# Attention scores between the last value units, another order of logits and first expert units, in a two-layer encoder trunk

**Profiler page.** One profiled execution on the slowest core, in us unless ns is written; L12 is line 12 of the kernel. 1 busy time (PEld: TensorE's weight loads), 2 busy tenths in 40 slices (PEclk: granted clock), 3 DMA queues, 4 the chain that ended last, 5 costly groups with the idle time before them and its releaser, 6 DMA issues.

```text
span 1656.7 us, 22177 instructions
## 1 busy us (share of the span) xinstructions
PE 1566.0 (95%) x8107; PEld 1329.9 (80%) x8107; DVE 1312.7 (79%) x1230; ACT 1059.8 (64%) x1003; POOL 70.1 (4%) x99
## 2 busy tenths in 40 slices
PE   6998889999898688999999999999999999999996
PEld 6987779999696367888888888888888888878875
DVE  4698665665755659889889889889889889889885
ACT  5555354434744557777777777777777777767774
POOL 3062010000000000000000000000000000000000
PEclk9998699999998889999999999999999999999999
DMA  9440267554545027999999999999999989999960
GB/s 302 149 132 28 78 169 250 178 202 158 200 156 177 2 83 261 377 377 354 378 356 321 373 383 356 374 332 346 379 375 358 377 329 354 377 338 341 384 258 26
DMA packets 201691, 445.27 MB, mean 269 GB/s; under 512 B 7182, under 2 KB 29946, under 8 KB 201642
## 3 DMA queue, kind: packets, MB, share of 16 engines
q1 hardware_dynamic: 199434, 437.34, 73.6%
q0 software_dynamic: 2208, 7.27, 1.8%
HBM read 443.51 MB, written 1.08 MB: 268 GB/s over the span
## 4 chain that ended last, share of the span: by engine, by line
PE 83%; DVE 11%; ACT 3%; issue 2%; DMA 1%; SPq 0%; DVEq 0%; POOL 0%; ACTq 0%
PE bank L1881 81%; DVE lo L1131 3%; PE bank L2347 1%; ACT hi L664 1%; DVE kT L1460 1%; DMA raw<-in_e_w_in 1%; DVE x L1194 1%; DVE nmax L1612 1%; DVE xn L1206 1%; DVE sc L1610 0%; PE bank L2246 0%; ACT hT_hi L709 0%; DVE hT_lo L1184 0%; DVE cout L1368 0%; DVE pr L1602 0%
## 5 line engine op out<-in xcount | busy, mean ns | idle before, releaser
L1131 DVE TENSOR_TENSOR lo<-raw,hi 128x2048 fp32r<-128x2048 f32 x415 | 950.1, 2295 | 209.6 <-ACT hi L664 209.2
L664 ACT ACTIVATE hi<-raw 128x2048 fp32r<-128x2048 f32 x415 | 795.6, 1919 | 354.7 <-PE bank L1881 351.5
L1881 PE MATMUL bank<-hi,he_hi 128*128 128x512 f32 x896 | 354.3, 395 | 4.4 <-DVE lo L1131 3.3
L1881 PE MATMUL bank<-hi,he_lo 128*128 128x512 f32 x896 | 349.4, 390 | 0.0
L1881 PE MATMUL bank<-lo,he_hi 128*128 128x512 f32 x896 | 348.9, 389 | 0.0
L1881 PEld LDWEIGHTS bank<-hi,he_hi 128*128 128x128 f32 x896 | 168.3, 188 | 39.3 <-DVE lo L1131 4.8
L1881 PEld LDWEIGHTS bank<-hi,he_lo 128*128 128x128 f32 x896 | 168.1, 188 | 35.8
L1881 PEld LDWEIGHTS bank<-lo,he_hi 128*128 128x128 f32 x896 | 168.4, 188 | 33.5
L1881 PE MATMUL bank<-hT_hi,hi 128*128 128x256 f32 x640 | 182.9, 286 | 1.3 <-DVE hT_lo L1184 1.3
L1881 PE MATMUL bank<-hT_lo,hi 128*128 128x256 f32 x640 | 182.0, 284 | 0.0
L1881 PE MATMUL bank<-hT_hi,lo 128*128 128x256 f32 x640 | 181.8, 284 | 0.0
(11 more groups left out here) (402 smaller groups left out, 1572.6 us busy)
## 6 DMA issues: line engine op xcount, KB each, us to landing
raw<-in_o_w_exp_gate SPq DMA_DIRECT2D x112, 1024.0 KB, 5.3
raw<-in_o_w_exp_up SPq DMA_DIRECT2D x112, 1024.0 KB, 5.3
raw<-in_o_w_exp_down SPq DMA_DIRECT2D x112, 1024.0 KB, 5.0
raw<-in_e_w_in SPq DMA_DIRECT2D x16, 1024.0 KB, 6.7
raw<-in_o_w_qkv SPq DMA_DIRECT2D x12, 1024.0 KB, 5.1
raw<-in_e_w_ffn_gate SPq DMA_DIRECT2D x11, 1024.0 KB, 5.8
raw<-in_e_w_ffn_up SPq DMA_DIRECT2D x11, 1024.0 KB, 5.4
raw<-in_e_w_ffn_down SPq DMA_DIRECT2D x11, 1024.0 KB, 5.6
```

Of the source, the lines that this page charges most:

```text
L664: A(hi[u % SPLIT][:, :], raw[u % RAW][:, :], ACT.Copy).then_inc(S["hi_ready"], 1)
L1131: TT(lo[u % SPLIT][:, :], raw[u % RAW][:, :], hi[u % SPLIT][:, :].bitcast(F32), ALU.subtract).then_inc(S["lo_ready"], 1)
L1881: return pe.matmul(o, l, r, start=first, stop=last, skip_group_check=True)
```

**Old kernel.**

| what | value |
|---|---|
| time, median of 3 runs | 1659.43 us (1659.09 to 1993.88) |
| profiled execution: time / span | 1658.41 us / 1656.7 us |
| PE busy | 1566.0 us (95%) |
| DVE busy | 1312.7 us (79%) |
| ACT busy | 1059.8 us (64%) |
| window 530 to 576 us (attention): PE / DVE / ACT busy | 30.27 / 33.53 / 27.69 us, granted clock 0.80 |
| window 600 to 620 us (router): PE / DVE / ACT busy | 14.92 / 11.71 / 13.22 us, granted clock 0.68 |
| window 620 to 633 us (first expert units): PE / DVE / ACT busy | 8.57 / 10.76 / 7.19 us, granted clock 0.97 |

**Task.**

```python
q_c, k_c, v_c = jnp.split(rmsnorm(x, o_norm_mix_pre) @ o_w_qkv, 3, axis=-1)
# 16 heads of 64; scores over 256 keys with a bias per head and a mask of 16 columns
o_c = neighborhood_attention(heads(q_c), heads(k_c), heads(v_c), o_rpb)
x = x + rmsnorm(o_c @ o_w_out, o_norm_mix_post)
h = rmsnorm(x, o_norm_ffn_pre)
logits = h @ w_router                            # 8 experts
top_val, top_idx = lax.top_k(logits, 2)          # gates: softmax of the two
for e in range(8):
    out = out + gates[..., e:e + 1] * ((silu(h @ w_gate[e]) * (h @ w_up[e])) @ w_down[e])
x = x + rmsnorm(out, o_norm_ffn_post)
# then a gated embedding p is projected and added
```

**Patch.** Head pair 0 is scored between the units of the last value projection, and the split of the output projection's third unit moves behind head 1 on both engines. The split of the turned outputs moves from heads 6, 10 and 14 to 8, 12 and 15. VectorE takes over the first two of the four copies of turned x (`hF`). The second expert unit's split (`ahead(U_MOE + 2)`) moves ahead of the logits' results on both engines. VectorE evacuates the last gathered part before the turned p. ScalarE's wait for the cleared banks and TensorE's read of the number of items move to where they are first needed.

```diff
--- before.py
+++ after.py
@@ -307,7 +307,7 @@
                 "act_step bnb_in cols_copied cols_done comb_done consts conv_done conv_silu cs_hi_done "
                 "diag_ready dt_done dt_mm dt_ready dve_step dxs_done e_done ehi elo "
                 "emul eps_added esilu eturned ff_hi ff_lo ff_mul ff_quarter ff_silu "
-                "first_gated g_done gates_done gath_done geh gel gm_done hF_copied hF_turned lgT_done lgT_copied "
+                "first_gated g_done gates_done gath_done geh gel gm_done hF_first hF_second hF_turned lgT_done lgT_copied "
                 "hT_hi_done hT_lo_done hi_ready ident_ready inverse_a items_ready job_evac job_exp job_mul "
                 "job_pe job_sub l_exp last_comb lg_done lo_ready logs_done mask_done mix_a "
                 "mix_b moe_acc moe_consts moe_init nm_done o_copied o_done oc_done pn_done "
@@ -936,10 +936,11 @@
                     ins = A(vc[:, t, (c - 4) * H:(c - 3) * H], B[2 * (c % 2) + t][:, :], ACT.Copy, scale=rstd[:, t:t + 1])
                 ins.then_inc(S["v_evac"], 1)
 
-            for c in range(6):
+            for c in range(5):
                 ahead(U_QKV + 2 * c + 2 + SPLIT)
-                if c >= 4:
+                if c == 4:
                     v_evac(c)
+            ahead(U_WOUT1 + 2)
             for i in range(C_HEADS + 1):
                 if i < C_HEADS:
                     act.wait_ge(S["nm_done"], i + 1)
@@ -950,6 +951,10 @@
                         ins = A(pr[i % 2][:, t, :], sc[i % 2][:, t, :], ACT.Exp, bias=nmax[:, i, t:t + 1],
                                 accum_out=den[:, t, i:i + 1])
                         ins.then_inc(S["e_done"], 1)
+                    if i == 0:
+                        v_evac(5)
+                if i == 1:
+                    ahead(U_WOUT1 + 3)
                 if i:
                     h = i - 1
                     act.wait_ge(S["pt_done"], h + 1)
@@ -959,8 +964,8 @@
                         act.wait_ge(S["turned" if q % 2 else "oc_done"], 4 * 5 + (q + 1) // 2 if q % 2 else q // 2 + 1)
                     A(prT[h % 4][:, :, :], B[6 + h % 2][:, :].rearrange("p (s t) -> p s t", s=NT),
                       ACT.Copy).then_inc(S["pt_copied"], 1)
-                if i in (6, 10, 14):
-                    turned(5, None, ((i - 6) // 4,))
+                if i in (8, 12, 15):
+                    turned(5, None, (i // 4 - 2 if i < 15 else 2,))
             turned(5, None, (3,))
             ahead(U_MOE)
             def mix1_ready(k):
@@ -972,10 +977,11 @@
             norm(4)
 
 
-            for j in range(4):
+            for j in (2, 3):
                 act.wait_ge(S["hF_turned"], j + 1)
                 A(hF[:, 2 * j:2 * j + 2, :], HF_BANKS[j][:, :].rearrange("p (k t) -> p k t", k=2),
-                  ACT.Copy).then_inc(S["hF_copied"], 1)
+                  ACT.Copy).then_inc(S["hF_second"], 1)
+            ahead(U_MOE + 2)
             act.wait_ge(S["lgT_done"], 1)
             A(lgT[:, :], B[4][0:N_EXPERTS, 0:SEQ], ACT.Copy).then_inc(S["lgT_copied"], 1)
             A(root[:, NT:], ones[:, 0:1], ACT.Exp)
@@ -985,7 +991,6 @@
 
             act.wait_ge(S["top_done"], 1)
             A(r1[:, 1, :, 0:1], r1[:, 0, :, 0:1], ACT.Exp).then_inc(S["top_exp"], 1)
-            ahead(U_MOE + 2)
             p_turned_hi(1)
 
 
@@ -1008,6 +1013,7 @@
             def y_high(i, turns, u=U_MOE - 1):
 
                 used(act, u, turns)
+                act.wait_ge(S["y_clear"], 1)
                 act.wait_ge(S["comb_done"], i + 1)
                 for hf in range(2):
                     ins = A(y_hi[:, hf * H:(hf + 1) * H], B[2 + hf][:, :], ACT.Copy)
@@ -1015,7 +1021,6 @@
 
             gather_evac(1)
             act.wait_ge(S["moe_init"], 1)
-            act.wait_ge(S["y_clear"], 1)
 
             def item(i, turns, k=None, g=None):
 
@@ -1612,20 +1618,27 @@
                 dve.tensor_reduce(nmax[:, h, :], sc[h % 2][:, :, :], AX.X, ALU.max, negate=True).then_inc(S["nm_done"], 1)
                 if h:
                     normalise(h - 1)
-                if h in (6, 10, 14):
-                    turned(5, None, ((h - 6) // 4,))
+                if h == 1:
+                    ahead(U_WOUT1 + 3)
+                if h in (8, 12, 15):
+                    turned(5, None, (h // 4 - 2 if h < 15 else 2,))
             normalise(C_HEADS - 1)
             turned(5, None, (3,))
             ahead(U_MOE)
             post(3, bank_src, lambda: ahead(U_MOE + 1))
 
             add_eps(2 * 4)
+            for j in range(2):
+                dve.wait_ge(S["hF_turned"], j + 1)
+                dve.tensor_copy(hF[:, 2 * j:2 * j + 2, :],
+                                HF_BANKS[j][:, :].rearrange("p (k t) -> p k t", k=2)).then_inc(S["hF_first"], 1)
             inverse_roots(2 * 4)
             dve.wait_ge(gb_in[0], 16 * 3)
             for t, hf in QUARTERS:
                 cols = slice(hf * H, (hf + 1) * H)
                 STT(xn[:, t, cols], x[:, t, cols], rstd[:, t:t + 1], gb[0][:, cols], ALU.mult, ALU.mult) \
                     .then_inc(S["xg_ready"], 1)
+            ahead(U_MOE + 2)
             dve.wait_ge(S["lg_done"], 1)
             for t in range(NT):
                 n = mark(TS(lg[:, t, :], B[5][:, 8 * t:8 * t + 8], rstd[:, t:t + 1], None, ALU.mult))
@@ -1694,9 +1707,8 @@
             link(dve.tensor_reduce(itf[:, 8:11], r3[:, 0, 0, :, :], AX.X, ALU.add))
             dve.tensor_copy(items[0:1, :], itf[0:1, :]).then_inc(S["items_ready"], 1)
             gather_evac(1, (2,))
+            gather_evac(1, (3,))
             p_turned_lo(1)
-            gather_evac(1, (3,))
-            ahead(U_MOE + 2)
             dve.memset(B[2][:, :], 0.0)
             dve.wait_ge(S["pT_lo_done"], 2)
             dve.memset(B[3][:, :], 0.0).then_inc(S["y_clear"], 1)
@@ -2209,6 +2221,17 @@
             turn_raw(4)
 
 
+            def attn_scores(p):
+                if p >= 2:
+
+                    pe.wait_ge(S["nm_done"], 2 * (p - 1))
+                for t in range(NT):
+                    for e in range(2):
+                        r = slice(C_HD * e, C_HD * (e + 1))
+                        ins = mm(B[2 * (p % 2) + e][:, t * SEQ:(t + 1) * SEQ], qcT[r, p, t * P:(t + 1) * P],
+                                 kcT[r, p, :], t == 0, True)
+                ins.then_inc(S["s_done"], 1)
+
             for c in range(6):
                 banks = [B[2 * (c % 2)], B[2 * (c % 2) + 1]]
                 if 2 <= c < 6:
@@ -2224,19 +2247,10 @@
                     ins.then_inc(S["unit_used"], 1)
                     if c == 0 and hf == 0:
                         spread_rstd(2)
-            pe.wait_ge(S["v_evac"], 2)
-
-            def attn_scores(p):
-                if p >= 2:
-
-                    pe.wait_ge(S["nm_done"], 2 * (p - 1))
-                for t in range(NT):
-                    for e in range(2):
-                        r = slice(C_HD * e, C_HD * (e + 1))
-                        ins = mm(B[2 * (p % 2) + e][:, t * SEQ:(t + 1) * SEQ], qcT[r, p, t * P:(t + 1) * P],
-                                 kcT[r, p, :], t == 0, True)
-                ins.then_inc(S["s_done"], 1)
-
+                    if c == 5 and hf == 0:
+
+                        pe.wait_ge(S["v_evac"], 1)
+                        attn_scores(0)
             def attn_turn(h):
                 pe.wait_ge(S["pn_done"], h + 1)
                 if h >= 2:
@@ -2260,7 +2274,7 @@
                                  p % 2 == 0 and s_ == 0, s_ == NT - 1)
                 ins.then_inc(S["turned" if p % 2 else "oc_done"], 1)
 
-            attn_scores(0)
+            pe.wait_ge(S["v_evac"], 2)
             for p in range(C_HEADS // 2 + 1):
                 if p + 1 < C_HEADS // 2:
                     attn_scores(p + 1)
@@ -2275,7 +2289,7 @@
 
 
             def logits(j):
-                pe.wait_ge(S["hF_copied"], j + 1)
+                pe.wait_ge(S["hF_first" if j < 2 else "hF_second"], j % 2 + 1)
                 for kt in (2 * j, 2 * j + 1):
                     ins = mm(B[4][0:N_EXPERTS, 0:SEQ], wr[:, kt, :], hF[:, kt, :], kt == 0, kt == KT - 1)
                 return ins
@@ -2372,8 +2386,6 @@
                     ins.then_inc(S["comb_done"], 1)
 
             gather(1, True)
-            pe.wait_ge(S["items_ready"], 1)
-            n_items = pe.value_load(items[0:1, 12:13], min_val=N_EXPERTS, max_val=MAX_ITEMS)
 
             pe.sem_inc(S["comb_done"], 1)
             pe.wait_ge(S["moe_init"], 1)
@@ -2455,6 +2467,8 @@
             with pe.Fori(0, PAIRS) as j:
                 pair(j * 2, j * (2 * FE_STEPS), j + 1, j + 2, j * 4 + 4)
             item(2 * PAIRS, 2 * PAIRS * FE_STEPS, 0, 1, k=PAIRS + 1, held=4 * PAIRS + 4, swap=1)
+            pe.wait_ge(S["items_ready"], 1)
+            n_items = pe.value_load(items[0:1, 12:13], min_val=N_EXPERTS, max_val=MAX_ITEMS)
             with pe.Fori(2 * PAIRS + 1, n_items) as i:
                 item(i, i * FE_STEPS, 1, 1, k=i - 2, g=i - 2, held=i * 4 - 12)
             combine(n_items + 0, 1, True)
```

**Forecast.** TensorE, busy 95% of the span, sets the end; ahead of the expert stage the order of work on three engines decides. Gains 0.3 + 0.3 + 0.9 + 3.4 = 4.9 us give 1654.5 us, range 1651.0 to 1657.8.

**Effect.** About level: a run takes 0.29% less time than it did.

The changed kernel took 1656.24 us (median of 12 runs, 1652.36 to 1657.25), beside 1660.93 us for the kernel before on the same chip (12 runs). The ratio is 0.9971, with a 95% interval of 0.9962 to 0.9980: 4.8 us less, 3.3 to 6.3. One execution of the kernel before took 1993.88 us, a fifth more than all others, and is left out of the ratio.

The account below looks back on a forecast made before the run.

Parts of the forecast that it names:

- 3.0 of the 3.3 us wait go: First expert units: of TensorE's 3.3 us wait for the third unit's low half, some 3.0 us should go.
- The copy of turned x on VectorE brings 0.9 us: Logits: TensorE waits 1.4 us for ScalarE's first copy; VectorE can copy while waiting for the root, about 0.9 us gained.
- The gather ends 0.4 us earlier: Ahead of the expert units: the 0.68 us subtraction no longer precedes the last gathered low half; gather ends 0.4 us earlier.
- Scores between the value units bring 0.3 us: First attention scores: head 0 scored inside the last value units; third head starts perhaps 0.3 us earlier, no more.
- The moved splits of turned outputs bring 0.3 us: Attention: two of three waits stay; the last, at head 15, overlaps a 0.4 us wait for the exponential; gain 0.3.
- The rival of the forecast: Attention: clock falls during VectorE's deferred split of about 4 us, slower later heads outweigh gains, 1661 us; no separate chance.

**Why the prediction was right in its sum and wrong in two of its steps.**

The forecast was 1654.5 us, 4.9 us less; measured were 4.8 us less (ratio 0.9971, 0.9962 to 0.9980) at 1656.24 us. The absolute time is 1.7 us off, as the forecast started from 1659.43 us for the kernel before, which over 12 executions took 1660.93.

**The main cause is the early split of the second expert unit.** Before, VectorE computed that unit's low half (2.28 us) between the gather and the clearing of two banks, ScalarE waited 4.47 us for the clearing before it loaded its table (1.28 us) and rounded the third unit (1.92), and TensorE, done with two units, waited 3.3 us for the third unit's low half. The change does this split while TensorE computes the logits, and ScalarE waits for the cleared banks only where it reads them. The wait fell to 0.5 us, and the stage from the last gathered low half to the first expert product from 15.08 to 12.33 us. With this split put back and all else of the change kept, the kernel took 1659.69 us, ratio 1.0000 (0.9988 to 1.0011), of which 0.6 us are a wait that the new order of the gather made longer there; with this split alone changed, 1657.05 us, ratio 0.9980 (0.9968 to 0.9992); with the whole router and expert part but the old attention, 1656.17 us, ratio 0.9972 (0.9961 to 0.9983), as fast as the whole change. The early split and the later wait for the cleared banks were moved together in every run. The later wait by itself could hardly have brought more than 1.45 us: so long VectorE stood ready, before, until ScalarE had rounded the unit.

Step by step, as the forecast put it:

- **3.0 of the 3.3 us wait go: right.** 2.8 went. VectorE's small operations leave the rest, as was said: the low half starts at 628.96, 0.25 us after the last of them. The forecast took the wait for all there was to gain. The runs show a second part: in two of the four traces with the late split the granted clock fell to the lower level right behind that wait (0.51 and 0.50 for 3 us), which made this stage 1.6 us longer, and the part behind it 0.8 to 0.9 us longer. None of the four traces with the early split has this. It is no pure loss, though: these two traces had a granted clock of 1.00 in the router stage, where the other two with the late split had 0.50 for 4 us, and that stage (from the last product for the projection's norm to VectorE's use of the logits) took 8.10 and 8.97 us in place of 11.81 and 11.82. Whether the clock behind the wait has a share in the timings was not tested by itself.
- **The copy of turned x on VectorE brings 0.9 us: right.** TensorE's wait fell from 1.4 to 0.5 us. Two traces with the late split and a granted clock of 1.00 at the logits bear it out: the router stage took 8.10 us with the shared copies and 8.97 with ScalarE's. But the forecast put the price of the early split in this stage at nothing: the turned logits were there at 612.57, and VectorE took them at 613.34, because it was still in the low half that had been moved there. Some 0.8 us went that way, and 1.2 us where the logits ran at a granted clock of 1.00 (10.17 us with the early split alone, against 8.97). The stage still became 1.4 us shorter, as the last 12 matmuls of the logits took 3.23 us in place of 4.45, with less of them at the lower clock. This 1.2 us was not forecast and is luck as far as these runs show: with the code of before, the same 12 matmuls took 4.45 us in one trace and 2.76 in another.
- **The gather ends 0.4 us earlier: wrong.** The stage from VectorE's use of the logits to the last gathered low half took 11.19 us before and 11.52 and 11.39 after. The 0.68 us subtraction did leave its place ahead of the last gathered low half, but VectorE then waited 0.40 us for TensorE's product, and only 0.2 us were won: the stage ends 0.73 us after TensorE's last product in place of 0.92. The gather matmuls ran at the lower clock for longer: groups of four matmuls started 0.86 us apart (620.27, 621.13), where before the last groups were 0.48 us apart. TensorE also waited 0.7 us longer for each of two results of VectorE ahead of the gather: 2.0 us in place of 1.3 for the choice of experts, 1.3 in place of 0.6 for the one-hot selectors.
- **Scores between the value units bring 0.3 us: right.** The stretch from the first copy of the values to the third head's scores went from 17.01 to 16.57 us, and it is 16.56 or 16.57 in all four traces with this order. The split taken off the front stands between heads 1 and 2 instead.
- **The moved splits of turned outputs bring 0.3 us: the size was wrong, and so was the idea that it would be kept.** All three waits of 1.93 us stayed, and the third now stands beside the wait for an exponential, as was forecast. But attention, from the third head's scores to the last copy of turned probabilities, became 2.3 us shorter. Before, the turn of head 14, the products of the pair before it and the turn of head 15 ended attention one behind the other, at the lower clock; with the last split at head 15 only the last turn comes after it. The chain before, and after:

```profile
571.72 1.11 PE bank L2246 x4
572.84 1.91 PE bank L1881 x8
574.74 1.06 PE bank L2246 x4
```

```profile
574.47 1.13 PE bank L2260 x4
```

How much of the 2.3 us this is stays open: with nothing but these splits moved attention became 1.0 us shorter. The projection then took 2.8 us longer. Windows of the kernel before and of the changed kernel, each with the granted clock as the third number from the right:

```profile
576.00:580.00 4.00, 3.52 (x19) 2.55 (x20) 0.76 (x2) 1.08 (x3) 2.13 (x4) 0.96 0.14 12
580.00:584.00 4.00, 4.00 (x19) 3.31 (x18) 0.00 (x0) 0.64 (x1) 2.32 (x4) 1.00 0.25 66
```

```profile
576.00:580.00 4.00, 3.73 (x12) 2.26 (x13) 0.76 (x2) 0.88 (x3) 1.45 (x4) 0.50 0.02 4
580.00:584.00 4.00, 4.00 (x14) 3.16 (x13) 0.00 (x0) 0.00 (x0) 3.00 (x4) 0.72 0.23 28
```

TensorE worked 3.73 of 4 us at half the clock and got through 12 matmuls instead of 19. The low level reached to about 582 us in place of 576, and some 6 us at half speed cost the 2.8 us. So nothing of attention's gain was left behind the projection: the two together took 67.71 us before, 68.16 and 68.21 in two traces of the changed kernel, 68.12 with the attention part alone and 67.49 with the early split undone. That the shorter attention is what makes the low clock reach further is read from these traces and was not tested. The rival of the forecast, that the clock falls while VectorE stands in the deferred split and slows the later heads until the gains are outweighed, did not come: from 530 to 552 us the granted clock was 0.84, against 0.73 before. What the clock took, it took in the projection.

So the total was met, but not term by term, and that it was met within 0.1 us is luck. The stages of the two traces add up to 3.8 us (attention part 0.0, router 1.4, gather -0.3, first units 2.75) where the forecast had 4.9 (0.6, 0.9, 0.4, 3.0); the timing's 4.8 us, with an interval of 3.3 to 6.3, holds both. The traces' router term holds the 1.2 us of higher clock that nobody forecast.

What stays open: the attention part alone (scores, deferred split and moved splits of turned outputs as changed, router and experts as before) was timed at 1657.85 us, ratio 0.9985 (0.9974 to 0.9996), about 2.5 us less than before, while its trace shows nothing gained in these stages. One trace of a kernel whose attention and projection are those of before has them at 71.67 us in place of 67.71, so the old order may have longer executions more often; one trace for each kernel cannot show that. Nor do the timings add up part by part: the attention part alone and the router and expert part alone brought 2.5 and 4.6 us, the whole change 4.8, and all of the change without the early split nothing. The intervals of these ratios are 3 to 4 us wide.

**What to carry to other kernels.**

Follow a wait of the bottleneck engine back through the in-order programs of its feeders: here 2.28 us of work on VectorE and a wait placed earlier than its reader needed were ahead of the work that TensorE stood waiting for, and some 15 us earlier VectorE had idle time in which it could do it, as ScalarE had. Where work is moved into idle time, check how long that idle time is to its end: the moved low half ran 0.8 us past the arrival of the logits, and 1.2 us were lost there where the logits ran at the full clock. And where TensorE's clock falls in a stage, a gain in front of it is no gain before the next stage has been measured too; compare stages between traces, not only their sum.

**What the runs showed of the hardware.**

- The same code took quite different times from one execution to the next. The part ahead of the change took 512.6 to 518.4 us in eight traces, and attention with projection 67.71, 67.61 and 71.67 us in three traces whose code there is the same. In the third the granted clock is low from about 575 to 585 us (0.55 from 574 to 582, 0.63 from 582 to 586), over the end of attention and the beginning of the projection. The router stage took 11.81 us at a granted clock of 0.50 from 604 to 608 us and 8.97 us at 1.00, with the same code. The page "TensorE: Matmul & The Clock Gate" of the Trainium skill, section "What's actually happening", says that the number of slow matmuls at the start of a kernel varies from run to run of one kernel, and that the clock has two levels only, 1.2 and 2.4 GHz. The traces agree on the levels: the projection's 128x512 matmuls took 0.39 us at a granted clock of 1.00 and 0.63 us at 0.50. They show the variation in the middle of a kernel.
- A wait of TensorE of 3.3 us left the granted clock at 1.00 in two traces, waits of 3.2 and 3.9 us were followed by 0.50 and 0.51 in two others, where the first expert units took 1.6 us more for it. In the first two the router stage ahead of the wait had run in part at 0.50, in the others its logits ran at 1.00.
- ScalarE loads a table ahead of the first rounding of the expert loop, 1.28 us, right behind the gather (624.31 to 625.59 us in the changed kernel); before, the load came behind the wait for the cleared banks, on the path to the low half that TensorE waited for. The page "ScalarE: Activation LUTs" of the Trainium skill, section "What ACT_TABLE_LOAD costs", gives about 1283 ns for the load; the trace agrees. It adds about 1380 ns of drain for each switch; the trace shows none of that here, as ScalarE's work ended 0.02 us ahead of the load and went on 0.01 us behind it.
